# Dealing gate units over 47 attention rounds, an earlier output split, and later turns of the merged branches

### What does this kernel compute?

```python
def second_block(x, c, ctx, ...):
    ...
    qa, qb, ga, gb = split_qg(p[..., KV_WIDTH:], q_norm_a[l], q_norm_b[l])
    ...
    oa = sweep_query_blocks(lambda qblk: gqa(qblk, ka_all, va_all), qa)      # 16 heads of 128, 4 KV heads
    ob = sweep_query_blocks(lambda qblk: diff_attn(qblk, kb_all, vb_all, lam, lam_init, sg), qb)  # 8 heads
    x_new = x + m_lat[2] * merge_branches(oa, ob, ga, gb, w_br_a[l], w_br_b[l], w_out[l])

def merge_branches(o_a, o_b, g_a, g_b, w_br_a, w_br_b, w_out):
    merged = jax.nn.sigmoid(g_a) * (o_a @ w_br_a) + jax.nn.sigmoid(g_b) * (o_b @ w_br_b)
    return merged @ w_out
```

### What does the change do?

The 58 units are dealt over 47 rounds, so that only the last round has none. The first of the six groups of head outputs is split at round 32, into tiles of keys and values whose heads are done; the second and third are split behind the last round; the groups' tiles are moved accordingly. VectorE does the first round's probabilities and the second round's maxima ahead of the low parts of gate units 3 to 5. The turns of merged results, their high and their low parts come one unit later in "branch" and in "out2".

```diff
--- before.py
+++ after.py
@@ -1070,7 +1070,8 @@
         HEADS = [head for i in range(8) for head in (("b", i), ("a", 2 * i), ("a", 2 * i + 1))]
         ROUNDS = [head + (qb,) for head in HEADS for qb in range(2)]
         SCORE_BANK = (0, 1, 4, 5)
-        LEAD, GATE_SLOTS, GATE_UNITS = 6, 44, 64
+        LEAD, GATE_SLOTS, GATE_UNITS = 6, 47, 64
+        O_FIRST = 32
         JOBS, at = [], 0
         for rd in ROUNDS:
             JOBS.append(list(range(at, at + (1 if rd[0] == "a" else 2))))
@@ -1093,8 +1094,22 @@
                 return KT_TOK[:, 0:2]
             return KV[:, 8:24].rearrange("p (c g) n -> p c g n", c=2)[:, :, g - 1, :]
 
+        OS_PAIRS = OS[:, 0:8].rearrange("p (a b) s n -> p a b s n", a=2)
+
         def o_split_to(q):
-            return XS[:, 4 * q:4 * q + 4] if q < 4 else OS[:, 4 * q - 16:4 * q - 12]
+            if q in (0, 4):
+                return OS_PAIRS[:, :, q // 2:q // 2 + 2]
+            return XS[:, 4 * (q % 5):4 * (q % 5) + 4].rearrange("p (a b) s n -> p a b s n", a=2)
+
+        def o_from(q):
+            return Q[:, 4 * q:4 * q + 4].rearrange("p (a b) n -> p a b n", a=2)
+
+        def branch_tile(part, k):
+            if k < 4:
+                t = (0, 1, 4, 5)[k] + 2 * part
+                return OS[:, t, 0], OS[:, t, 1]
+            t = k - 4 * part
+            return XS[:, t, 0], XS[:, t, 1]
 
         SUBSQ, SUB_ROOT = bf(6144, 8, L), SM[:, 288:304]
         NEGMAX, SUMS, RSUM = SM[:, 96:160], SM[:, 160:224], SM[:, 224:288]
@@ -1466,12 +1481,15 @@
                                          accum_out=SUMS[:, n:n + 1]).then_inc(S("exp_ready"), 1)
 
             def o_hi(q):
+                if q == 0:
+                    act.wait_ge(S("pv_done"), 12)
+                else:
+                    group_used(act, PHASES["gates"], GATE_UNITS - 1)
                 if q < 4:
                     act.wait_ge(S("o_ready"), 6 * q + 6)
-                    group_used(act, PHASES["gates"], GATE_UNITS - 1)
                 else:
                     act.wait_ge(S("o_normed"), 4 * q - 12)
-                nc.scalar.activation(o_split_to(q)[:, :, 0], Q[:, 4 * q:4 * q + 4], ACT.Copy).then_inc(S("o_hi"), 1)
+                nc.scalar.activation(o_split_to(q)[:, :, :, 0], o_from(q), ACT.Copy).then_inc(S("o_hi"), 1)
 
             q_out(4)
             q_square(5)
@@ -1495,8 +1513,10 @@
                 nc.scalar.activation(PTT[:, (rd // 2) % 2, :, qb * P:(qb + 1) * P],
                                      PS[:, 6, :].rearrange("p (c q) -> p c q", c=4),
                                      ACT.Copy).then_inc(S("pt_ready"), 1)
-                if rd > GATE_SLOTS:
-                    o_hi(rd - GATE_SLOTS - 1)
+                if rd == O_FIRST:
+                    o_hi(0)
+            o_hi(1)
+            o_hi(2)
 
             def gate_open(g):
                 act.wait_ge(S("gate_kept"), 16)
@@ -1527,7 +1547,7 @@
                     gate_open(j // 2)
                 if j % 2 == 0 and u == 6:
                     gate_open(4 + j // 2)
-                if j % 2 == 0 and j > 0 and u == 1:
+                if j % 2 == 0 and j > 0 and u == 2:
                     merged_hi(j // 2 - 1)
 
             stream_act_tokens(act, "branch", lambda b, j, n: None, branch_late)
@@ -1544,7 +1564,7 @@
                 nc.scalar.activation(TOK[:, j % 2], PS[:, 4 + j % 2, :], ACT.Copy).then_inc(S("row_copied"), 1)
 
             def out2_late(j, u):
-                if (j, u) == (0, 1):
+                if (j, u) == (0, 2):
                     merged_hi(3)
                 if u == 5:
                     row_copy("out2", j)
@@ -2214,30 +2234,35 @@
             def o_lo(q):
                 dve.wait_ge(S("o_hi"), q + 1)
                 to = o_split_to(q)
-                nc.vector.tensor_tensor(to[:, :, 1], Q[:, 4 * q:4 * q + 4], r(to[:, :, 0]),
+                nc.vector.tensor_tensor(to[:, :, :, 1], o_from(q), r(to[:, :, :, 0]),
                                         ALU.subtract).then_inc(S("o_split"), 1)
 
             q_stage(5, 0)
             gate_lo(0)
             q_stage(5, 1)
+            maxima(0)
             gate_lo(1)
             q_stage(5, 2)
-            maxima(0)
             q_stage(5, 3)
             gate_lo(2)
             q_stage(5, 4)
+            probabilities(0)
+            maxima(1)
             for n in range(3, LEAD):
                 gate_lo(n)
             for rd in range(len(ROUNDS)):
-                if rd + 1 < len(ROUNDS):
+                if 0 < rd < len(ROUNDS) - 1:
                     maxima(rd + 1)
-                probabilities(rd)
+                if rd > 0:
+                    probabilities(rd)
                 for n in gate_units(rd - 1):
                     gate_lo(n)
                 if rd % 2 == 1 and rd >= 3:
                     output(rd // 2 - 1)
-                if rd > GATE_SLOTS:
-                    o_lo(rd - GATE_SLOTS - 1)
+                if rd == O_FIRST:
+                    o_lo(0)
+            o_lo(1)
+            o_lo(2)
 
             def norm_outputs(half):
                 dve.wait_ge(S("sub_spread"), half + 1)
@@ -2322,7 +2347,7 @@
                 return evac
 
             stream_dve_tokens(dve, "out2", gated_residual("out2"),
-                              lambda j, u: merged_lo(3) if (j, u) == (0, 1) else None)
+                              lambda j, u: merged_lo(3) if (j, u) == (0, 2) else None)
             ada_done(dve, "out2")
             ada_bias(3 * KT, 5 * KT, 0)
             ch.wait()
@@ -2756,8 +2781,6 @@
                         ins = nc.tensor.transpose(BACK[:, f, c * P:c * P + P], TOK[:, c, f * P:f * P + P], ident)
                 ins.then_inc(turned_back, 1)
 
-            branch_rhs = [split_rhs(XS), split_rhs(OS)]
-
             def branch_first(j):
                 if j == 0:
                     pe.wait_ge(S("gate_kept"), 16)
@@ -2773,10 +2796,10 @@
                     sub_spread(u // 2 - 2)
                 if (j, u) == (1, 1):
                     pe.wait_ge(S("o_split"), 6)
-                if j % 2 == 0 and j > 0 and u == 0:
+                if j % 2 == 0 and j > 0 and u == 1:
                     turn_merged(j // 2 - 1)
 
-            stream_pe_tokens(pe, "branch", lambda j, k: branch_rhs[j % 2](j, k),
+            stream_pe_tokens(pe, "branch", lambda j, k: branch_tile(j % 2, k),
                              lambda u: pe.wait_ge(S("o_split"), u // 2 + 1), branch_first, branch_late)
 
             def spread_gain(name, m, j):
@@ -2792,7 +2815,7 @@
                 mm.then_inc(S("gain_spread"), 1)
 
             def out2_late(j, u):
-                if (j, u) == (0, 0):
+                if (j, u) == (0, 1):
                     turn_merged(3)
                 if u == 4:
                     if j == 0:
```

### What did one profiled run look like?

How to read it: one execution, slowest core, us unless ns; L and a number is a source line. 1 busy time by engine, 2 the same in 40 slices (tenths; PEclk the granted TensorE clock), 3 DMA queues, 4 the chain that set the end, 5 groups by cost and what they waited for, 6 DMA issues and landing times.

```text
span 2964.4 us, 34882 instructions
## 1 busy us (share of the span) xinstructions
PE 2885.5 (97%) x13733; PEld 2385.0 (80%) x13733; DVE 1976.6 (67%) x2536; ACT 1343.5 (45%) x1661; POOL 23.6 (1%) x47
## 2 busy tenths in 40 slices
PE   7999999999999999999999999999989999999999
PEld 7887788888888887788888777778878888888887
DVE  5675788989876666853447777767666656655444
ACT  5444454444444446632334555554444444444333
POOL 2000000000000000000000000000000000000000
PEclk9999999999999999999999999999999999999999
DMA  6443767777788776633346555547756777776664
GB/s 221 122 135 121 234 207 242 252 250 246 249 262 248 248 246 229 193 92 100 92 134 187 170 178 177 177 137 253 233 177 214 221 221 220 220 219 206 191 190 154
DMA packets 299955, 583.25 MB, mean 197 GB/s; under 512 B 18393, under 2 KB 18801, under 8 KB 299152
## 3 DMA queue, kind: packets, MB, share of 16 engines
q1 hardware_dynamic: 297472, 573.06, 62.3%
q0 software_dynamic: 2320, 7.96, 0.9%
HBM read 578.85 MB, written 2.10 MB: 196 GB/s over the span
## 4 chain that ended last, share of the span: by engine, by line
PE 91%; DVE 5%; ACT 2%; issue 2%; DMA 0%; SPq 0%; ACTq 0%; DVEq 0%
PE psum L501 21%; PE psum L504 21%; PE psum L503 21%; PE psum L559 3%; PE psum L561 3%; PE psum L560 3%; PE psum L2666 2%; PE psum L2668 2%; PE psum L2667 2%; PE psum L474 2%; PE psum L476 1%; PE psum L477 1%; PE psum L2684 1%; PE psum L520 1%; PE psum L2694 1%
## 5 line engine op out<-in xcount | busy, mean ns | idle before, releaser
L683 DVE TENSOR_TENSOR w_lo<-w_raw,w_hi 128x1024 fp32r<-128x1024 f32 x720 | 877.6, 1224 | 601.7 <-ACT w_hi L616 598.3
L616 ACT ACTIVATE w_hi<-w_raw 128x1024 fp32r<-128x1024 f32 x720 | 762.8, 1060 | 1052.6 <-PE psum L504 1052.3
L501 PE MATMUL psum<-w_hi,x_split 128*128 128x512 f32 x1984 | 785.1, 396 | 10.3 <-issue 4.0
L504 PE MATMUL psum<-w_hi,x_split 128*128 128x512 f32 x1984 | 777.0, 392 | 0.0
L503 PE MATMUL psum<-w_lo,x_split 128*128 128x512 f32 x1984 | 776.5, 391 | 0.0
L501 PEld LDWEIGHTS psum<-w_hi,x_split 128*128 128x128 f32 x1984 | 375.3, 189 | 88.1 <-issue 6.9
L504 PEld LDWEIGHTS psum<-w_hi,x_split 128*128 128x128 f32 x1984 | 374.8, 189 | 79.1
L503 PEld LDWEIGHTS psum<-w_lo,x_split 128*128 128x128 f32 x1984 | 375.3, 189 | 75.5
L501 PE MATMUL psum<-w_hi,hidden_split 128*128 128x512 f32 x704 | 274.8, 390 | 0.0
L637 DVE SCALAR_TENSOR_TENSOR stat<-w_raw,conditions,stat 128x512 f32<-128x512 f32 x360 | 269.8, 749 | 6.8
L504 PE MATMUL psum<-w_hi,hidden_split 128*128 128x512 f32 x704 | 274.0, 389 | 0.0
(11 more groups left out here) (353 smaller groups left out, 3455.6 us busy)
## 6 DMA issues: line engine op xcount, KB each, us to landing
w_raw<-in_w_in SPq DMA_DIRECT2D x216, 512.0 KB, 3.7
w_raw<-in_w_ada SPq DMA_DIRECT2D x192, 512.0 KB, 4.6
w_raw<-in_w_ffn_up SPq DMA_DIRECT2D x176, 512.0 KB, 4.5
w_raw<-in_w_ffn_down SPq DMA_DIRECT2D x88, 512.0 KB, 5.8
w_raw<-in_w_ff_gate SPq DMA_DIRECT2D x88, 512.0 KB, 4.0
w_raw<-in_w_ff_up SPq DMA_DIRECT2D x88, 512.0 KB, 4.4
w_raw<-in_w_ff_down SPq DMA_DIRECT2D x88, 512.0 KB, 3.8
w_raw<-in_w_out SPq DMA_DIRECT2D x64, 512.0 KB, 5.1
```

The costliest lines, as they stand in the source:

```text
L501: nc.tensor.matmul(to, x_hi[:, tokens], hi, start=u == 0 and t == 0, stop=False, skip_group_check=True)
L504: mm = nc.tensor.matmul(to, x_lo[:, tokens], hi, start=False, stop=end and t == 1, skip_group_check=True)
L616: nc.scalar.activation(w_hi[:, b.slot(n)], raw[:, b.raw_slot(k)], ACT.Copy).then_inc(w_rounded, 1)
L683: nc.vector.tensor_tensor(w_lo[:, slot], raw[:, b.raw_slot(k)], r(w_hi[:, slot]), ALU.subtract).then_inc(w_split, 1)
```

### How long did it take before?

| | before |
|---|---|
| median of the runs | 2968.5 us |
| profiled execution, its own time | 2966.2 us |
| its span in the trace | 2964.4 us |
| TensorE matmul busy | 2885.5 us (97%) |
| VectorE busy | 1976.6 us (67%) |
| ScalarE busy | 1343.5 us (45%) |
| chain that ended last | PE 91%, DVE 5%, ACT 2%, issue 2% |

### What was predicted before the run?

TensorE, busy for 97% of the span, was taken to bound the kernel. Waits of 11.5 us and 5.4 us of clock gave at most 17 us; 13 us were taken, forecasting 2955.5 us, range 2951 to 2964 us.

### What happened to the run time?

The edit hardly moved the run time (-0.15%).

| | before | after |
|---|---|---|
| median of the runs | 2967.4 us (20 runs) | 2962.7 us (20 runs) |
| ratio of after to before | | 0.9985, 95% interval 0.9978 to 0.9992 |
| span of the profiled execution | 2964.4 us | 2959.9 us |
| first gate unit to the first gain spread of out2 | 464.3 us | 459.3 us |

The kernel is 4 to 5 us faster, where 13 us were forecast: the time lies inside the forecast range of 2951 to 2964 us, near its slow end, but the gain is about a third of the expected one. The 20 runs before hold two slow ones (9394.2 and 7386.4 us), which the ratio leaves out. The last line of the table counts from the first weight load of the gate units (1656.1 us before, 1657.1 us after) to the first spread of gains in out2 (2120.4 and 2116.4 us): the stretch that the change touches is 5.0 us shorter, so the whole gain lies there, and so does what is missing.

A forecast was written before the change was run, and what follows sets the result against it.

The forecast's parts named there:

- TensorE bounds the kernel: Whole kernel: TensorE is busy for 97% of the span, so only its idle or lower-clock time can be won back.
- nothing is to be had: Middle of the rounds, 1700 to 1920 us: TensorE is busy for 219.99 of 220 us at full clock, so no gain.
- The first wait: Start of the rounds: transposes wait 5.7 us for the first probabilities; that should go, with 1 to 3 us kept back.
- The last rounds' waits: Last rounds, without gate units: transposes wait 4.5 us for probabilities; matmuls should fill that in all but the last round.
- The turns of the merged result: Turns of merged: they wait 1.3 us, and one unit later they should not.
- The strongest way to the other side: Rounds cut to one unit: probabilities 0.3 us late in 40 rounds, first units starved; 12 us lost, ending at 2974 us.
- The sum's ceiling: Attention rounds: 11.5 us of waits plus 5.4 us from full clock around the first and last waits, at most 17 us.

### Why was the prediction wrong: the dealing had a price in the middle of the rounds?

The change does bring about what was summed, and something that was not. The main cause of the small gain is a new wait. Eight gate units make a group, which adds up in one pair of PSUM banks; dealing the units over 47 rounds makes three groups end inside a round, with the next group's first unit right behind, and TensorE waits there 4.7 us in all for ScalarE to copy the finished group out. Another 1.7 us of clock was lost behind the last of these waits. With the same dealing shifted by a quarter of a unit, so that no group ends inside a round, the kernel took 2952.8 us, a ratio of 0.9952 to before, instead of 0.9985; shifted so that four groups do, it took 2962.9 us with four waits, 6.5 us in all.

The steps of the prediction, one by one:

- "TensorE bounds the kernel": yes. It was busy for 97% of the span before and after, and every gain and loss found was idle time or clock of TensorE.
- In the middle of the rounds, where TensorE was busy for 219.99 of 220 us, "nothing is to be had": this is the step that failed. It was right that nothing could be won there, and it was taken to mean that nothing would change there. But the dealing of units changes every round in the middle. After the change TensorE was busy for 215.35 us of the 220, and the sum had no term for it; the new wait is 4.7 us, and 1.7 us of clock went behind it.
- The first wait, 5.7 us for the first probabilities: 1.5 us remain, for the second probabilities behind delayed low parts, as the prediction had kept back (1 to 3 us), and the clock there is full. With the start alone put back, the 5.7 us wait was there again and the kernel took 2970.4 us (1.0007 of before against 0.9985). That is 6.5 us for this part alone, with some 3 us of uncertainty; the whole gain was 4 to 5 us.
- The last rounds' waits, 4.5 us, filled by gate matmuls: they went, but the matmuls were not needed for most of it, so this term came out right in part by luck. With the units over 44 rounds again, so that the last four rounds had none, and the rest of the change kept, the transposes waited 1.1 us there and the kernel took 2953.3 us. Moving the output splits out of those rounds was enough for 3.4 of the 4.5 us; the 47 rounds added nothing that could be measured in the time (2952.8 us where no group ends inside a round). Whether the matmuls alone would have filled the wait, with the splits left in place, no run shows.
- The turns of the merged result, 1.3 us: that wait is gone from the trace. No run tried them alone.
- The strongest way to the other side named the right part, the dealing, and the wrong mechanism. It feared probabilities 0.3 us late in 40 rounds and first units without their low parts. TensorE waited for probabilities in two places, 2.2 us in all (1.5 us of it at the start), and no gate unit waited for a low part; and the rounds with two units fell only from 14 to 11.

The sum's ceiling of 17 us, and the 13 us taken from it, were near what the change brings without that price, though the last rounds reached their part mostly by the moved splits: with the dealing shifted so that no group ends inside a round the kernel gained 14 us (2966.3 to 2952.8 us). The whole sum, from the first gate unit to the first gain spread of out2: TensorE's waits were 12.1 us before, 8.2 us after, 2.1 us with that shifted dealing; the clock's shortfall (1 minus the granted clock, times 10 us, over the 10 us stretches up to 1980 us) was 6.8, 5.1 and 1.7 us. Waits and clock together make a gain of 5.6 us for the change and 9.5 us more for the shifted dealing; the stretch measured 464.3, 459.3 and 449.2 us, so 5.0 and 10.1. These are single profiled runs; that of the shifted dealing was the fastest of its five, 2949.8 us.

Why the wait is 2.2 us and not the copies' 0.6: on ScalarE, which takes its instructions in order, the copies stand behind exponentials that wait for VectorE; ahead of one of these it stood idle for 2.57 us with the first half of the group ready to be copied. With the copies put ahead of the exponentials and nothing else changed, the three waits fell from 4.7 to 1.6 us, the clock stayed full behind them, and the kernel took 2956.6 us (0.9971). In round 21, where VectorE had its maximum ready early and 0.60 us of other work stood on TensorE between the two groups, the wait was 0.25 us in either order.

What stays open: the clock's part of the 10 us. Some of it follows the wait (after the third one the granted clock was 0.92 and 0.91 for two stretches of 10 us, 1.7 us lost). The rest lies at the sums of squares told of below, where the loss was 1.7 us in the kernel before and with the shifted dealing, and 3.4 us in all the others, also with 44 rounds, where no gate copy was waited for. The clock differs between runs of one kernel too: over the 20 runs of the change its mean went from 0.986 to 0.991 and the time, with it, from 2965.5 to 2956.9 us. So that rest may be chance; no run settles it.

### What carries over to other kernels?

When work is dealt over slots by a formula, changing the number of slots also changes where its groups end. Mark in which slot each accumulation ends and the next begins, and what stands between them on TensorE; keep the two apart, which left no wait here, or copy the finished banks out ahead of anything that waits for another engine, which left 1.6 of 4.7 us. A stretch that is 100% busy has nothing to give, but it has all to lose, so each part of a change that touches it needs a term in the sum.

### What did the runs show of the hardware that was not expected?

The granted clock fell at a place where the profile shows TensorE busy. The branch phase does its sums of squares as 32 passes of one column each; here in the kernel before (start us, us, what):

```profile
1968.66 0.39 PE L504 MATMUL psum<-w_hi,x_split 128*128 128x512 f32 x1
1968.88 3.90 PE L2734 MATMUL psum<-constants,region_b 128*128 128x1 f32 x32
1972.65 0.77 PE L501 MATMUL psum<-w_hi,x_split 128*128 128x512 f32 x1
1973.22 0.63 PE L503 MATMUL psum<-w_lo,x_split 128*128 128x512 f32 x1
1973.65 0.63 PE L504 MATMUL psum<-w_hi,x_split 128*128 128x512 f32 x1
1974.07 0.63 PE L501 MATMUL psum<-w_hi,x_split 128*128 128x512 f32 x1
```

There is no idle time in front of any of these lines, and TensorE was busy for 9.71 of the 10 us from 1970 us; yet the granted clock there was 0.83, and behind the 3.90 us the matmuls of 512 columns start 0.57 and then 0.43 and 0.42 us apart, where elsewhere they start 0.23 us apart. That is the lower of the two levels, 1.2 GHz against 2.4 GHz. The Trainium skill names these two as the states that one will see ("TensorE: Matmul & The Clock Gate", section "What's actually happening"); the spacing agrees, being close to a factor of two.

After a wait the clock did not always fall. The 5.7 us wait at the start cost 3.4 us of clock (0.66 in the 10 us from 1680 us) in the kernel before. In the same kernel the 4.1 us wait in the last rounds cost 1.7 us. Of the change's two waits of 2.2 us, the one at 1726 us cost none, and the one at 1878 us cost 1.7 us; with the start put back, the same two waits, again 2.2 us, cost 1.7 us each; and with the dealing that ends four groups inside a round, the waits of 2.5 us at 1763 us and 2.6 us at 1915 us cost none and 1.7 us. So of six waits of 2.2 to 2.6 us two cost nothing and four 1.7 us.
